# An expert stage entered by column quarters without a barrier, and the first norm ahead of the small vectors

### What is the reference?

```python
def recurrent_block(h, norm_g, w_in, ...):      # the first thing computed
    u = rmsnorm(h, norm_g)
    z = u @ w_in
    y = gelu(z[..., :1024])
    xr = causal_conv(z[..., 1024:], conv_w, conv_b)
    ...

def second_block(x, ...):
    for layer in range(2):
        h = rms_norm(x, mix_norm[layer])
        x = x + hybrid_mixer(h, ...)             # ends in y @ w_out
        h = rms_norm(x, ffn_norm[layer])
        if layer % 2 == 0:
            x = x + swiglu_2(h, ...)
        else:
            x = x + moe_swiglu(h, ...)           # the last stage
    return rms_norm(x, final_norm)

def moe_swiglu(h, w_router, w_gate, w_up, w_down):   # 8 experts, top 2
    logits = t @ w_router                            # 256 x 8
    top_val, top_idx = top_k(logits, 2)
    top_w = softmax(top_val)
    for e in range(8):
        y += combine[:, e:e+1] * swiglu_2(t, w_gate[e], w_up[e], w_down[e])
```

### What does the change do?

At the start: VectorE does the norm's arithmetic before it copies the small vectors; SyncE asks for the first weight tile once the constants are in, and that tile comes in two column halves, each with its own wait on TensorE.

Ahead of the experts: the barrier is gone. Each quarter of `x` is turned as soon as it is added, within the output projection (`turn_columns`), scaled by ScalarE into a new tile `xT` (`turned_gains`) and squared by quarters (`square_columns`), and its part of the logits is multiplied between the quarters of the projection (`logits`). The sum of squares and the root run beside the ranking. The gathered tokens lie in four banks, and the first gate product waits for `xml` quarter by quarter. Two splits of weight parts move: part -10 ahead of the last quarter's addition, the low part of -9 behind `xml`.

```diff
 GIVE_BANKS = [5, 6, 7, 2]
+FIRST_BANKS = [5, 6, 2, 7]
...
+                with ExitStack() as two:
+                    xT = sbuf("xT", [P, KD, S], stack=two)
                 xg = sbuf("xg", [P, D], stack=inner)
-                with ExitStack() as two:
-                    gb = sbuf("gb", [P, D], stack=two)
...
-            def barrier(self, name):
-
-                self.n += 1
-                marks[name] = self.n
-                self.eng.drain().then_inc(stage, 1)
-                self.eng.wait_ge(stage, 3 * self.n)
...
             def turn_columns(site, q):
 
                 pe.wait_ge(x_added, 4 * site + q + 1)
                 b = me.s.claim(pe)
+                turned_columns[q] = me.s.n
...
-                    if q and SITES[site][1]:
+                    if q:
                         turn_columns(site, q - 1)
+                    if q > 1 and between:
+                        between(q - 2)
 
 
             norm()
             columns(1)
+            pe.wait_ge(x_in, 32)
             for t in (2, 3):
...
                 for c in range(4):
+                    if c == (2 if t == 2 else 0):
+                        arrived(pe, ("a_in", t))
                     product_T(me.v, ("a_in", t), c, ua)
...
-                out_project(2 + layer, lambda: turn_sum(1))
-
+                out_project(2 + layer, lambda: turn_sum(1), between=logits if layer else None)
+
+            def logits(q):
+
+                if q == 0:
+                    pe.wait_ge(small_in, 32)
+                    logits_in.append(me.v.claim(pe))
+                pe.wait_ge(s_read, turned_columns[q])
+                for k in (2 * q, 2 * q + 1):
+                    for m in range(M):
+                        t = mm(ps[:, logits_in[0], m * E:(m + 1) * E], xT[:, k, m * P:(m + 1) * P], wr[:, k * E:(k + 1) * E],
+                               start=(k == 0 and m == 0), stop=(k == KD - 1 and m == M - 1))
+                return t
+
+            logits_in = []
             mixer(0)
             ffn("ffn2", (me.s, me.s))
             mixer(1)
-            pe.wait_ge(x_added, me.g.n)
-
-
-            me.barrier("moe")
-            turned = []
-            for j in range(4):
-                ring = (me.v, me.a)[j % 2]
-                b = ring.claim(pe)
-                for kk_ in range(2):
-                    for m in range(M):
-                        t = tr(ps[:, b, (kk_ * M + m) * P:(kk_ * M + m + 1) * P], x[:, m, (2 * j + kk_) * P:(2 * j + kk_ + 1) * P], ident)
-                t.then_inc(ring.filled, 1)
-                turned.append((ring.read, ring.n))
-
-            pe.wait_ge(small_in, 32)
-            b = me.v.claim(pe)
-            for j in range(4):
-                pe.wait_ge(*turned[j])
-                for k in (2 * j, 2 * j + 1):
-                    for m in range(M):
-                        t = mm(ps[:, b, m * E:(m + 1) * E], uT[:, k, m * P:(m + 1) * P], wr[:, k * E:(k + 1) * E],
-                               start=(k == 0 and m == 0), stop=(k == KD - 1 and m == M - 1))
-            t.then_inc(v_filled, 1)
+
+
+            turn_columns(3, 3)
+            logits(2)
+            logits(3).then_inc(v_filled, 1)
...
                 for k in range(KD):
-                    o = ps[:, 5 + k // 4, (k % 4) * P:(k % 4 + 1) * P]
+                    o = ps[:, FIRST_BANKS[k // 2], (k % 2) * P:(k % 2 + 1) * P]
                     mm(o, x[:, 0, k * P:(k + 1) * P], pick[:, 0, :], start=True, stop=False)
                     t = mm(o, x[:, 1, k * P:(k + 1) * P], pick[:, 1, :], start=False, stop=True)
-                    if k % 4 == 3:
+                    if k % 2:
                         t.then_inc(picked, 1)
...
-            def columns_product(up, p, j0, it):
+            def columns_product(up, p, j0, it, first=False):
...
                     pe.wait_ge(lo_done, part_count(j0 + i, it))
+                    if first:
+                        pe.wait_ge(xl_ready, i + 1)
...
             gather()
-            pe.wait_ge(xh_first, 2)
-            pe.wait_ge(xl_ready, 1)
-            gate(0, -12, 0)
+            columns_product(0, 0, -12, 0, first=True)
             up(0, -8, 0)
...
+            def turned_gains(q):
+
+                b = me.s.take(act)
+                for kk_ in range(2):
+                    k = 2 * q + kk_
+                    t = fn(xT[:, k, :], ps[:, b, kk_ * S:(kk_ + 1) * S], ACT.Copy, scale=col("ffn_norm_2", KD + k))
+                t.then_inc(s_read, 1)
...
                     high_out(site, 2)
                     split_high(-12)
+                    turned_gains(0)
                     high_out(site, 3)
+                    square_columns(site, 0)
+                    square_columns(site, 1)
                     split_high(-11)
+                    turned_gains(1)
+                    split_high(-10)
+                    square_columns(site, 2)
+                    turned_gains(2)
+                    turned_gains(3)
+                    square_columns(site, 3)
                     return
...
-            me.barrier("moe")
-            for j in (1, 3):
-                b = me.a.take(act)
-                for kk_ in range(2):
-                    k = 2 * j + kk_
-                    t = fn(uT[:, k, :], ps[:, b, kk_ * S:(kk_ + 1) * S], ACT.Copy, scale=col("ffn_norm_2", KD + k))
-                t.then_inc(a_read, 1)
-            for m in range(M):
-                fn(xg[:] if m else gb[:], x[:, m, :], ACT.Square, accum_out=small[:, m:m + 1]).then_inc(norm_sq, 1)
             me.see(norm_ms)
             fn(small[:, 4:6], small[:, 2:4], ACT.Sqrt).then_inc(norm_rt, 1)
-            split_high(-10)
             split_high(-9)
 
 
-            for j in range(2):
+            for j in range(4):
                 act.wait_ge(picked, j + 1)
-                for k in range(4 * j, 4 * j + 4):
-                    t = fn(xmh[:, k, :], ps[:, 5 + j, (k % 4) * P:(k % 4 + 1) * P], ACT.Copy, scale=col("ffn_norm_2", KD + k))
+                for k in (2 * j, 2 * j + 1):
+                    t = fn(xmh[:, k, :], ps[:, FIRST_BANKS[k // 2], (k % 2) * P:(k % 2 + 1) * P], ACT.Copy, scale=col("ffn_norm_2", KD + k))
                 t.then_inc(xh_first, 1)
...
-            def norm(g=None):
-
-                me.norms += 1
+            def norm(g):
+
                 me.see(norm_sq, M)
                 v.tensor_scalar(small[:, 2:4], small[:, 0:2], 1.0 / D, EPS, ALU.mult, ALU.add).then_inc(norm_ms, 1)
                 me.see(norm_rt)
                 link(v.reciprocal(small[:, 6:8], small[:, 4:6]))
                 for m in range(M):
                     v.tensor_scalar(xn[:, m, :], x[:, m, :], small[:, 6 + m:7 + m], None, ALU.mult).then_inc(norm_xn, 1)
-                if g is None:
-                    return
+                columns(0)
+                dve.wait_ge(v_read, me.v.n)
...
                     split_low(-12)
                     add_columns(2)
                     split_low(-11)
+                    split_low(-10)
                     add_columns(3)
                     return
...
-            columns(0)
-            dve.wait_ge(v_read, me.v.n)
             dve.wait_ge(x_in, 16)
...
-            me.barrier("moe")
-            for j in (0, 2):
-                b = me.v.take(dve)
-                for kk_ in range(2):
-                    k = 2 * j + kk_
-                    t = v.tensor_scalar(uT[:, k, :], ps[:, b, kk_ * S:(kk_ + 1) * S], col("ffn_norm_2", KD + k), None, ALU.mult)
-                t.then_inc(v_read, 1)
-            me.norms += 1
-            me.see(norm_sq, M)
-            v.tensor_scalar(small[:, 2:4], small[:, 0:2], 1.0 / D, EPS, ALU.mult, ALU.add).then_inc(norm_ms, 1)
-            me.see(norm_rt)
-            link(v.reciprocal(small[:, 6:8], small[:, 4:6]))
-
-
             b = me.v.take(dve)
             v.tensor_copy(R_["logit"], ps[:, b, 0:M * E]).then_inc(v_read, 1)
             dve.wait_ge(v_read, me.v.n)
+            sum_squares()
...
             dve.nop().then_inc(sel_ready, 1)
+            me.see(norm_rt)
+            link(v.reciprocal(small[:, 6:8], small[:, 4:6]))
...
-            split_low(-10)
-            split_low(-9)
             link(v.tensor_tensor(per_m("scaled"), lm, over_e(small[:, 6:8]), ALU.mult))
             link(v.tensor_reduce(R_["neg_max"], per_m("scaled"), AX.X, ALU.max))
             link(v.tensor_scalar(R_["neg_max"], R_["neg_max"], -1.0, None, ALU.mult))
             dve.nop().then_inc(lmax_ready, 1)
-            for j in range(2):
+            for j in range(4):
                 dve.wait_ge(xh_first, j + 1)
-                for k in range(4 * j, 4 * j + 4):
-                    t = v.scalar_tensor_tensor(xml[:, k, :], ps[:, 5 + j, (k % 4) * P:(k % 4 + 1) * P], col("ffn_norm_2", KD + k),
+                for k in (2 * j, 2 * j + 1):
+                    t = v.scalar_tensor_tensor(xml[:, k, :], ps[:, FIRST_BANKS[k // 2], (k % 2) * P:(k % 2 + 1) * P], col("ffn_norm_2", KD + k),
                                                xmh[:, k, :].bitcast(F32), ALU.mult, ALU.subtract)
```

(36 more changed lines are left out.)

### What did one profiled run look like?

One profiled execution on the slowest core, in us unless ns is written; L12 is line 12 of the kernel. 1 busy time (PEld: TensorE's weight loads), 2 busy tenths in 40 slices (PEclk: granted clock), 3 DMA queues, 4 the chain that ended last, 5 costly groups with the idle time before them and its releaser, 6 DMA issues.

```text
span 2361.4 us, 31652 instructions
## 1 busy us (share of the span) xinstructions
PE 2308.6 (98%) x12274; PEld 1946.2 (82%) x12274; DVE 1698.5 (72%) x1612; ACT 1376.8 (58%) x1253; POOL 100.3 (4%) x111
## 2 busy tenths in 40 slices
PE   7999999999999999999999989999999999999998
PEld 6978857888889978888899788888888888888886
DVE  6655555655556776455666668888888898989897
ACT  4633314553446855433567457777777777777775
POOL 0000020000001100000011001000000000000020
PEclk9999999899999999999999999999999999999999
DMA  6555345155435336455243389999999999999992
GB/s 219 184 209 213 143 138 191 51 214 213 175 115 182 109 108 248 162 195 213 94 166 108 138 319 414 393 387 371 380 377 391 368 391 368 390 368 384 375 387 120
DMA packets 204633, 588.63 MB, mean 249 GB/s; under 512 B 9164, under 2 KB 17552, under 8 KB 204544
## 3 DMA queue, kind: packets, MB, share of 16 engines
q1 hardware_dynamic: 197696, 564.28, 64.3%
q0 software_dynamic: 6656, 23.04, 2.6%
q10 hardware_dynamic: 192, 0.05, 0.0%
HBM read 573.19 MB, written 14.16 MB: 249 GB/s over the span
## 4 chain that ended last, share of the span: by engine, by line
PE 94%; DVE 3%; ACT 1%; issue 1%; DMA 1%; ACTq 0%; DVEq 0%
PE ps L1406 9%; PE ps L1405 9%; PE ps L1407 9%; PE ps L782 8%; PE ps L784 8%; PE ps L783 8%; PE ps L1445 4%; PE ps L1444 4%; PE ps L1446 4%; PE ps L667 4%; PE ps L677 3%; PE ps L676 3%; PE ps L678 3%; PE ps L659 2%; PE ps L1179 1%; PE ps L1180 1%
## 5 line engine op out<-in xcount | busy, mean ns | idle before, releaser
L2072 DVE TENSOR_TENSOR more_low<-more_parts,high_parts 128x2048 fp32r<-128x2048 f32 x192 | 432.0, 2288 | 35.3 <-ACT high_parts L1514 34.3
L1514 ACT ACTIVATE high_parts<-more_parts 128x2048 fp32r<-128x2048 f32 x192 | 364.5, 1918 | 101.3 <-PE ps L1446 51.8
L1405 PE MATMUL ps<-high_parts,xmh 128*128 128x512 f32 x896 | 352.8, 394 | 2.4 <-issue 2.4
L1407 PE MATMUL ps<-high_parts,xml 128*128 128x512 f32 x896 | 349.4, 390 | 0.0
L2072 DVE TENSOR_TENSOR raw_low<-raw,high_parts 128x2048 fp32r<-128x2048 f32 x144 | 324.1, 2288 | 27.8 <-ACT high_parts L1514 27.8
L1514 ACT ACTIVATE high_parts<-raw 128x2048 fp32r<-128x2048 f32 x144 | 275.8, 1920 | 93.2 <-PE ps L1407 49.8
L1641 ACT ACTIVATE wh<-raw 128x4096 fp32r<-128x4096 f32 (+1 forms) x57 | 196.8, 3452 | 190.0 <-PE ps L784 176.8
L2250 DVE TENSOR_TENSOR wl<-raw,wh 128x4096 fp32r<-128x4096 f32 (+1 forms) x57 | 239.3, 4197 | 71.7 <-ACT wh L1641 71.7
L782 PE MATMUL ps<-wh,xh 128*128 128x512 f32 (+1 forms) x632 | 244.2, 386 | 3.1 <-issue 2.5
L784 PE MATMUL ps<-wh,xl 128*128 128x512 f32 (+1 forms) x632 | 239.9, 380 | 0.0
L783 PE MATMUL ps<-wl,xh 128*128 128x512 f32 (+1 forms) x632 | 239.7, 379 | 0.0
(11 more groups left out here) (555 smaller groups left out, 4464.7 us busy)
## 6 DMA issues: line engine op xcount, KB each, us to landing
more_parts<-in_moe_w_gate SPq DMA_DIRECT2D x78, 1024.0 KB, 5.3
more_parts<-in_moe_w_up SPq DMA_DIRECT2D x66, 1024.0 KB, 7.2
raw<-in_moe_w_down SPq DMA_DIRECT2D x64, 1024.0 KB, 6.3
more_parts<-in_moe_w_down SPq DMA_DIRECT2D x48, 1024.0 KB, 6.7
raw<-in_moe_w_up SPq DMA_DIRECT2D x46, 1024.0 KB, 5.3
raw<-in_w_in SPq DMA_DIRECT2D x22, 2048.0 KB, 8.1
raw<-in_f_w_in SPq DMA_DIRECT2D x20, 2048.0 KB, 8.5
raw<-in_moe_w_gate SPq DMA_DIRECT2D x34, 1024.0 KB, 6.7
```

The source lines that it names most:

```text
L1405: mm(o, xmh[:, k, :], hi[:, cs], start=(k == 0), stop=False)
L1407: t = mm(o, xml[:, k, :], hi[:, cs], start=False, stop=(k == KD - 1))
L1514: fn(part_high(j), part_raw(j), ACT.Copy).then_inc(hi_done, 1)
L2072: v.tensor_tensor(part_low(j), part_raw(j), part_high(j).bitcast(F32), ALU.subtract).then_inc(lo_done, 1)
```

### How fast was the old version?

| what | value |
|---|---|
| time, median of 3 runs | 2362.54 us (2361.96 to 2364.03) |
| the profiled execution's own time | 2363.0 us |
| its span in the profile | 2361.4 us |
| PE (TensorE matmul) busy | 2308.6 us, 98% |
| DVE (VectorE) busy | 1698.5 us, 72% |
| ACT (ScalarE) busy | 1376.8 us, 58% |
| chain that ended last | PE 94%, DVE 3%, ACT 1%, issue 1%, DMA 1% |
| HBM traffic | 573.19 MB read, 249 GB/s over the span |

### Faster or slower?

New time over old: 0.9973, so close to no change.

| | time, median | its lowest to highest |
|---|---|---|
| kernel before, run beside it | 2362.36 us | 2358.75 to 2364.03 |
| changed kernel | 2355.11 us | 2352.58 to 2358.18 |

The ratio is 0.9973, with a 95% interval of 0.9964 to 0.9981: 6.4 us faster by the ratio (4.5 to 8.5), 7.25 us by the medians. The ratio of a comparison is not quite the quotient of its medians; where the two differ much, both are given. The profiled executions lie further apart than that: 2361.4 us before, 2351.8 us after, 9.6 us.

A forecast was written before the change was run, and what follows sets the result against it. TensorE was taken to bound the kernel; 1.6 us from the start and 1.4 us from the expert entry sum to 3.0 us, from 2362.5 to about 2359.5 us, range 2356.0 to 2362.6 us.

The forecast's parts named there:

- What bounds: Expert loop: TensorE is busy all of a 100 us stretch, so what its queue gains ahead should reach the end undiminished.
- The start, forecast at 1.6 us: Kernel start: with the norm first, its root skips a 1.67 us wait; transposes and first product come about 1.6 us earlier.
- The entry, forecast at 1.4 us: Expert entry, last addition to first gate product: ranking about 1.1 us later, gap nearly gone, net about 1.4 us saved.
- the 2.7 us: Output projection: two quarters turned and one quarter of logits ahead of its last quarter end it some 2.7 us later.
- The gap between gather and gate: Expert entry: TensorE's 2.44 us idle between gather and first gate product nearly vanishes with quarter waits.
- The clock, which stood in the forecast only as something that might stay up over the gather: Gather: TensorE's clock, granted at half there, would give more if it stayed up; no size given.
- The rival named in the forecast: Projection and first products stall behind ScalarE's 1.9 us weight split and deferred split: near 2367.5 us; slower by over 0.2%: 0.04.

### Why was the prediction wrong: the entry's gain was put at half, and the clock was left out?

The forecast was 2359.5 us, 3.0 under the kernel before, and no less than 2356.0. Measured were 2355.11 us beside 2362.36, and 2355.80 beside 2361.02 when repeated: 6.4 and 6.6 us by the ratios of 0.9973 and 0.9972.

**The main cause of the outcome.** TensorE reaches the first gate product of the experts 2.9 us sooner by its new way in, and the loop behind it keeps that. From the last turn of the gated sum to the first gate product it took 37.33 us in place of 40.25; 37.76 in the repeated trace, 37.45 with the entry's change alone, and 40.0 to 40.2 in three other kernels with the old entry. With the entry's change alone the kernel took 2357.23 us beside 2360.80 (ratio 0.9987): 3.1 us faster (0.9 to 5.2). That is about half of the timed gain, and the half that is shown.

The other half is in part argued and in part open. The first product moved from 18.15 to 16.29 us, and in the profiled pair these 1.9 us reached the expert entry whole. But with the start's change alone the kernel took 2360.74 us beside 2360.80, no difference (within 2.1 us), and in the repeated trace only 0.5 us of this lead was left at 882 us. Even with all of it, the two shifts make 4.6 to 4.8 us. The timed gain lies 1.6 to 2 us above that by the ratios, though its intervals (4.5 to 8.5 us, and 3.8 to 9.4) just hold 4.6 (by the medians it is 7.25 and 5.2 us). The likeliest source of the excess is TensorE's clock, granted at either 1.2 or 2.4 GHz, which decided 1.6 and 3.2 us in single stretches of the profiled pair. In the repeat, executions with a mean granted clock of 0.995 or more were 4.9 us apart (2359.3 and 2354.35 us), those below it 8.0 us (2364.8 and 2356.8). But the mean clock over all executions was no higher in the changed kernel (0.9938, against 0.9944), so that share stays argued.

**What bounds.** That TensorE bounds the expert loop and that what is gained right ahead of it stays was right: the changed kernel was 9.5 us ahead at the first gate product and 9.6 us ahead at the end in the profiled pair, 4.6 and 4.7 us in the repeat. The loop gave nothing back. For the start, more than 1300 us further ahead, it was taken over without a look at what lies between. There, behind a weight tile that landed late, TensorE waited 0.6 us near 115 us in the repeated trace and 2.1 us in another kernel with the same start, and half-speed stretches came and went.

**The start, forecast at 1.6 us.** Right in mechanism and size for the shift of the first product, not shown as time: the norm's root no longer waited 1.67 us, the transposes came 1.6 us and the first product 1.9 us sooner, with its half tile in. It needs both parts: with the norm's order alone TensorE waited 1.9 us for the tile and the product came at 18.31 us, with the earlier tile alone it came at 17.92.

**The entry, forecast at 1.4 us, measured 2.9.** This is the step that failed, by its size. The forecast let the projection end 2.7 us later by the turns and logits moved into it, and the last logits 0.9 us later. A quarter of the columns takes four transposes, 0.44 us; what is left of the 2.7 us after one set of logits (0.9) prices a turn at twice that, although the row of 16 transposes in 1.94 us gives a quarter as 0.48. So what stands ahead of the last quarter is two turns and one set of logits, 1.8 us: the last addition began 22.64 us after the last turn of the gated sum, in place of 20.86. Behind it the forecast left 4.6 us to the end of the logits, and it took 3.7. Together the logits ended 1.0 us sooner than before in place of 0.9 us later: from the same mark, 26.3 us after it in place of 27.3. The gap between gather and gate, 2.44 us, went as forecast. With the gate made to wait for all four quarters, 1.45 us of it came back, and the entry took 39.5 us in place of 37.3 (the rest of the difference is a gather with more of its matmuls at half clock). Of the entry's 2.9 us, 2.4 are this gap and 1.0 the barrier's stretch, less some 0.5 for a longer wait for the ranking and a gather that had more of its matmuls at half clock. With 2.9 us here and all else as forecast, the sum is 4.5 us, near 2358, still inside the range. That the measured 2355.11 us lies below 2356.0 hangs on the excess above, which the forecast put at nothing.

**The clock, which stood in the forecast only as something that might stay up over the gather.** It did not: most of the gather ran at the lower level, 0.50, before and after. But it was not neutral elsewhere. In the profiled pair it accounts for the 4.8 us above the shifts. The first products ran at half until 21.5 us in the kernel before and at full speed from 16.3 us after (1.6 us), and a half-speed stretch at 428 to 438 us was absent after (3.2 us). With the change run again, both were back to about what they had been before, and the span was 4.7 us under the kernel before. That is near the sum of the two shifts by luck: 2.5 us came from the entry, 0.5 was left of the start, and 1.6 came from another half-speed stretch, at 1236.7 to 1240.1 us in the kernel before, that this execution did not have. So the rise at the start came at another point in two runs of one kernel. The Trainium skill states the same of it (TensorE: Matmul & The Clock Gate, Part 1: The HAM clock gate): the array starts at 1.2 GHz and the point at which it goes to 2.4 GHz differs between runs of one kernel. The traces agree: in the two of the whole change, the first matmuls at full speed came before 18 us in the one and after 20 us in the other.

**Is the clock's part chance or the change's?** That stays open, and some facts speak against pure chance. In two of four traces with the new start the clock rose near 15 us, ahead of the first product; in the traces without it, it rose at 21.2 to 24.1 us (but for a kernel given ten extra transposes). With the norm's order alone, the time was 3.5 us above the kernel before (ratio 1.0017, 1.0007 to 1.0026); run again, it was 4.7 us above by the medians, but 1.0009 (0.9997 to 1.0021) by the ratio. In both of its traces the half-speed stretch around the gather lasted 13.7 us in place of 6.8, so that the entry took 42.9 us in each, against 40.25, and the clock fell a second time at the first gate products, behind the old entry's 2.44 us gap, for some 1.5 us more. It may be that the start decides with what lead the later waits meet the clock's falls; no run shows it. None of the four traces with the new entry shows that second fall, also not the one in which the gate waited 1.45 us; but of six with the old entry only these two do. Whether the new entry owes a part of its gain to never meeting it, and in how many executions the kernel before does, stays open: a time by itself doesn't show where the clock fell.

**The rival named in the forecast**, that ScalarE's weight splits would stall the projection and the deferred split the first products (2367.5 us), did not come: the last addition waited 0.47 us for its matmuls, and after the ranking TensorE waited nowhere between the gather's first matmul and the loop.

### What carries over to other kernels?

Count the instructions of a piece before pricing it: one row with a count (16 transposes in 1.94 us) gives the price, and a factor of two in it helped to turn a gain of 1.0 us into a cost of 0.9 here. Where an engine waits for two things that are ready at the same time, a change of one alone gives next to nothing (0.2 us sooner or later here), and only both bring the first product 1.8 us forward. A lead that is won early has still to be followed to the end, mark by mark: 2.1 us at the first product were 0.5 by 882 us in one trace, behind a late weight tile and other small waits. And where a kernel's traces show TensorE's clock falling on the way, a difference of 3 us in 2360 between one pair of profiles is not yet an effect: compare the same matmuls in both traces, set apart the stretches where only the granted clock differs, and see whether they return in another profile.

### What did the runs show of the hardware?

- The clock fell under work. With the norm alone ahead, it was granted at 0.57 from 1398 to 1402 us while TensorE was busy for all 4 us; in the kernel before the change at 0.53 from 427 to 438 us while TensorE was busy for all 11, after 7 us in which it had been busy for 6.0. In the first case the last wait, 2.44 us, had ended at 1397.95 us, and the clock fell at 1398.2.
- Transposes alone raised the clock. Ten transposes of the identity ahead of the norm's made those take 2.53 us in place of 3.68, with nothing but transposes before them. The Trainium skill says otherwise (TensorE: Matmul & The Clock Gate, Part 4: PE-mode transpose), that the full clock does not engage for transposes; for the float32 ones of this kernel the measurement decides.
- A clock raised early was not kept: in that kernel it was back at 0.50 by 18 us, after two waits of 0.98 and 1.05 us with little work between them.
- One weight tile's landing varied: the load of 1 MB that is needed near 110 us took 6.45 us from its issue to ScalarE's use of it in the kernel before and the first trace of the changed one, 7.1 in its repeat and 8.55 in the kernel whose gate waits for all four quarters. TensorE then waited 0, 0.6 and 2.1 us.
